# Reordering the norms between the first feed-forward part and the projections

## The diff under test

The first of the two residual additions of chunk 1 moves behind the last emptying of a down sum, next to the second. For chunks 2 and 3 the gate was multiplied on VectorE, block by block together with the root (`gate_blocks`), and the residual was added in one operation; now ScalarE multiplies the gate block by block (`weigh`, as for chunks 0 and 1), and VectorE multiplies by the root and adds, half by half (`divide`, `add_half`). ScalarE takes the roots of post chunks 2 and 3 earlier in its order, the root of pre chunk 1 ahead of the first rows of the projections and behind four gates. The means of pre chunks 2 and 3 stand earlier in TensorE's order: after position 2 instead of 6 in tile 3's first step, and in tile 4's second step instead of tile 5's first.

```diff
-    mean_after = {(0, 1, 7): (pre1, 1), (1, 0, 7): (post, 2), (1, 1, 7): (post, 3), (3, 0, 6): (pre1, 2), (5, 0, 2): (pre1, 3)}
+    mean_after = {(0, 1, 7): (pre1, 1), (1, 0, 7): (post, 2), (1, 1, 7): (post, 3), (3, 0, 2): (pre1, 2), (4, 1, 2): (pre1, 3)}
...
             post.square(act, 2)
             post.square(act, 3)
+            post.weigh(act, 2, A_HALF)
+            pre1.root(act, 1)
             rows_out(0)
-            pre1.root(act, 1)
             pre1.round_b(act, 1)
+            post.root(act, 2)
             pre1.round_a(act, 1)
-            post.root(act, 2)
+            post.weigh(act, 2, B_HALF)
+            post.root(act, 3)
             rows_out(1)
-            post.root(act, 3)
+            post.weigh(act, 3, A_HALF)
+            post.weigh(act, 3, B_HALF)
             residual_square(2)
             rows_out(2)
             pre1.root(act, 2)
...
             post.divide(dve, 1, A_HALF)
-            post.add_half(dve, 1, A_HALF)
             post.divide(dve, 1, B_HALF)
             normalised(0, lambda: evacuate(i, 1, 2))
             evacuate(i, 1, 3)
...
             evacuate(i, 1, 6)
             evacuate(i, 1, 7)
+            post.add_half(dve, 1, A_HALF)
             post.add_half(dve, 1, B_HALF)
             pre1.fold(dve, 1)
             normalised(1)
             pre1.low_parts_b(dve, 1)
+            post.invert(dve, 2)
             pre1.low_part_a(dve, 1)
-            post.invert(dve, 2)
-            post.gate_blocks(dve, 2, range(KB))
             dve.wait_ge(x_again[2], 16)
-            post.add(dve, 2)
+            for half in (A_HALF, B_HALF):
+                post.divide(dve, 2, half)
+                post.add_half(dve, 2, half)
             post.invert(dve, 3)
             pre1.fold(dve, 2)
-            post.gate_blocks(dve, 3, range(0, 4))
+            dve.wait_ge(x_again[3], 16)
+            post.divide(dve, 3, A_HALF)
+            post.add_half(dve, 3, A_HALF)
             normalised(2)
             pre1.low_parts_b(dve, 2)
-            post.gate_blocks(dve, 3, range(4, KB))
+            post.divide(dve, 3, B_HALF)
+            post.add_half(dve, 3, B_HALF)
             pre1.low_part_a(dve, 2)
-            dve.wait_ge(x_again[3], 16)
-            post.add(dve, 3)
             pre1.fold(dve, 3)
```

More of the change, by code:

```diff
@@ L406, in __init__ @@
         self.k, self.i, self.o, self.x, self.sq, self.ring, self.bank = k, i, o, x, sq, ring, bank
-        (self.squared, self.mean_done, self.rooted, self.inverted, self.gated, self.weighed, self.divided, self.x_ready) = [
-            k.sem(f"{name}_{n}") for n in ("squared", "mean", "rooted", "inverted", "gated", "weighed", "divided", "x_ready")]
+        (self.squared, self.mean_done, self.rooted, self.inverted, self.weighed, self.divided, self.x_ready) = [
+            k.sem(f"{name}_{n}") for n in ("squared", "mean", "rooted", "inverted", "weighed", "divided", "x_ready")]
     folds, fold, mean, root, invert = (), PreNorm.fold, PreNorm.mean, PreNorm.root, PreNorm.invert
@@ L415, in square @@
         act.activation(self.sq(c), self.o(c), ACT.Square).then_inc(self.squared, 1)
-    WEIGHED = 2
     def weigh(self, act, c, half):
@@ L432, in add_half @@
         dve.tensor_tensor(self.x(c)[:, half], self.x(c)[:, half], self.o(c)[:, half], ALU.add).then_inc(self.x_ready, 1)
[L434 to L442, removed]
     def added(self, eng, c):
```

## The computation

```python
def trunk_layer(x, mod, w, mixer_fn):
    def modulated(x, i):
        return rmsnorm(x, w['norm_pre'][i]) * (1 + mod[:, 3 * i + 1, None]) + mod[:, 3 * i, None]

    def residual(x, out, i, weight):
        return x + weight * mod[:, 3 * i + 2, None] * rmsnorm(out, w['norm_post'][i])

    x = residual(x, swiglu(modulated(x, 0), w['ffn_w1'][0], w['ffn_w3'][0], w['ffn_w2'][0]), 0, 0.5)
    mix, ctx_tensors = mixer_fn(modulated(x, 1))
    ...
```

## The kernel as it stood

| | us |
|---|---|
| median of 3 runs (1193.53 to 1216.0) | 1193.77 |
| the profiled execution's own time | 1193.94 |
| its span on the slowest core (the others from 1184.0) | 1192.1 |
| TensorE (matmul) busy | 1148.6 (96%) |
| VectorE busy | 729.9 (61%) |
| ScalarE busy | 389.8 (33%) |
| GpSimd busy | 120.0 (10%) |

### Profiler output for the unedited kernel

How to read it: one execution, slowest core, us unless ns; L and a number is a source line. 1 busy time by engine, 2 the same in 40 slices (tenths; PEclk the granted TensorE clock), 3 DMA queues, 4 the chain that set the end, 5 groups by cost and what they waited for, 6 DMA issues and landing times. The chain is left out here.

```text
span 1192.1 us, 15223 instructions; the slowest of 8 cores (1184.0 to 1192.1 us)
## 1 busy us (share of the span) xinstructions
PE 1148.6 (96%) x6152; PEld 993.1 (83%) x6152; DVE 729.9 (61%) x1261; ACT 389.8 (33%) x616; POOL 120.0 (10%) x85
## 2 busy tenths in 40 slices
PE   7999999999999999999999999989999897999995
PEld 7878888888888888888888888878998686899995
DVE  3876546574737556464647372678456676798962
ACT  4242211212111111121121112754353356687751
POOL 0000101010100101010101000330033321000000
PEclk8899999999999999999999999989988899999998
DMA  9903424242331514142423105020234013767950
GB/s 281 331 31 106 127 66 125 71 142 71 106 106 55 152 42 140 55 124 71 141 71 115 62 1 181 1 73 22 75 104 157 1 55 118 232 212 241 290 177 24
DMA packets 31706, 135.82 MB, mean 114 GB/s; under 512 B 4241, under 2 KB 6463, under 8 KB 25747
## 3 DMA queue, kind: packets, MB, share of 16 engines
q1 hardware_dynamic: 31635, 134.84, 36.6%
HBM read 133.68 MB, written 1.14 MB: 113 GB/s over the span
## 5 line engine op out<-in xcount | busy, mean ns | idle before, releaser
L217 PE MATMUL banks<-h_hi,f_hi 128*128 128x512 f32 x704 | 277.3, 394 | 1.5 <-DVE h_lo L395 1.5
L218 PE MATMUL banks<-h_lo,f_hi 128*128 128x512 f32 x704 | 275.6, 391 | 0.0
L219 PE MATMUL banks<-h_hi,f_lo 128*128 128x512 f32 x704 | 275.5, 391 | 0.0
L217 PEld LDWEIGHTS banks<-h_hi,f_hi 128*128 128x128 f32 x704 | 133.2, 189 | 31.0 <-DVE h_lo L395 2.6
L1579 DVE TENSOR_TENSOR f_act<-banks,f_act 128x512 f32<-128x512 f32 x44 | 30.4, 691 | 206.1 <-ACT f_act L1261 206.1
L219 PEld LDWEIGHTS banks<-h_hi,f_lo 128*128 128x128 f32 x704 | 133.2, 189 | 27.9
L218 PEld LDWEIGHTS banks<-h_lo,f_hi 128*128 128x128 f32 x704 | 133.4, 189 | 27.3
L217 PE MATMUL banks<-f_hid_hi,f_hi 128*128 128x512 f32 x352 | 138.6, 394 | 4.3 <-DVE acc L1598 4.3
L1598 DVE TENSOR_TENSOR acc<-banks,acc 128x512 f32<-128x512 f32 x160 | 108.4, 688 | 54.8 <-PE banks L219 54.7
L219 PE MATMUL banks<-f_hid_hi,f_lo 128*128 128x512 f32 x352 | 138.1, 392 | 0.0
L218 PE MATMUL banks<-f_hid_lo,f_hi 128*128 128x512 f32 x352 | 137.9, 392 | 0.0
(11 more groups left out here) (293 smaller groups left out, 1772.7 us busy)
## 6 DMA issues: line engine op xcount, KB each, us to landing
f_raw<-ffn SPq DMA_DIRECT2D x66, 512.0 KB, 4.9
ada<-w_ada SPq DMA_DIRECT2D x28, 1024.0 KB, 6.3
last_raw<-ffn SPq DMA_DIRECT2D x44, 512.0 KB, 5.0
last_raw<-ffn_down SPq DMA_DIRECT2D x16, 704.0 KB, 6.8
ada_first<-w_ada SPq DMA_DIRECT2D x8, 1024.0 KB, 24.7
pw_raw<-w_pw SPq DMA_DIRECT2D x12, 512.0 KB, 5.0
acc<-x SPq DMA_DIRECT2D x4, 1024.0 KB, 20.0
x<-x SPq DMA_DIRECT2D x4, 1024.0 KB, 13.5
```

The costliest lines, as they stand in the source:

```text
L217: pe.matmul(out, w_hi, x_hi, start=first, stop=False, **kw)
L218: pe.matmul(out, w_hi, x_lo, start=False, stop=False, **kw)
L219: return pe.matmul(out, w_lo, x_hi, start=False, stop=last, **kw)
```

## Forecast, written ahead of the run

TensorE was taken to bound the kernel, stopping only when VectorE is late; 6.3 us for the addition plus 0.4 at chunk 3 takes 1193.8 to about 1187, likeliest 1187.2 us, between 1183 and 1192.

## Timing with the edit

Faster: a run takes 0.72% less time than it did.

The changed kernel takes 0.9928 of the time before, with a 95% interval of 0.9915 to 0.9940: of 1193.77 us that is 8.6 us less (7.2 to 10.1). The runs that count lie between 1182.94 and 1183.99 us, and the profiled execution took 1183.96 us with a span of 1182.2 us on its slowest core, core 4.

What follows compares the result with a forecast made beforehand.

Steps and rivals of the forecast that it cites:

- The main cause: Last down blocks: chunk 1's residual addition beside GpSimd's splits delays emptying of down sums; moving it gains 6.3 us, clock included.
- The clock: Behind the 3.42 and 0.84 us waits in the down blocks: granted clock 0.66 over 10 us, counted within the 6.3 us.
- no gain at chunk 2: Projections: VectorE has chunk 2 ready late; TensorE waits 0.7, 0.9 and 1.3 us, so no gain is counted there.
- The 0.29 us, at chunk 3: Projections, chunk 3: a gain of 0.3 to 0.5 us, entered in the sum as 0.4 us.
- Gates and means: Projections: gates on ScalarE replace eight operations of 3.22 us, four halves a whole addition; earlier mean waits about 0.7 us.
- The other side: ScalarE's 16 more gates delay root and rounding of chunks 1 and 2 by 4 us each, clock falls; about 1196 us.

## Afterwards

### Why the prediction was right about the cause and short in the size

**The main cause, as predicted.** The forecast was that one residual addition on VectorE ran beside GpSimd's splits of the projection weights, held up the emptying of the down sums, and that moving it gives 6.3 us. With the addition moved alone, the stretch from the last eight down blocks to projection tile 0 fell to 15.7 us, as in the whole change, from 20.2 to 22.3 us, and the kernel took 0.9942 of the time before. The addition takes 4.47 us beside GpSimd and 1.22 elsewhere; with GpSimd's split started 2.9 us later and the addition left in its place, it took 1.23 us and the stretch 17.4 us on all eight cores. So the larger part of these 6.3 us is a conflict of two engines and the clock that the wait cost, and the smaller part, 1.7 us, is the place in VectorE's order, with 0.3 us of waiting for low parts that met the later split.

The trace of the kernel before shows the conflict in both directions. GpSimd's two splits started at 771.07 and 774.7 us; the shorter took 3.63 us. The addition has its start at 771.32 us and its end at 775.79, that is 1.1 us behind the end of the first split, and the second split took 4.55 us, 0.9 us more. The divisions, of which one input lies in PSUM, ran beside the splits in 1.21 us. ScalarE's rounding for the second split also ran beside the addition and was moved together with the split, but a VectorE addition of two tensors in SBUF took its usual 1.22 us beside ScalarE's squares (at 788.50 us after the change), and it is GpSimd's split that grew. The Trainium skill, SBUF — State Buffer, section "Who interferes with whom", has it that a VectorE instruction with two inputs in SBUF contends with a GpSimd instruction that reads SBUF, and that the port pair they share is an exclusive lock. This trace agrees, in the 4.47 us of the addition against the 1.21 us of the divisions.

**The clock, as predicted.** The forecast took the low clock behind the 3.42 us wait as part of that cost. Before, the slowest core ran at 0.66 of the clock from 780 to 790 us, with 0.50 (1.2 GHz) up to 786; after, at 1.00 (2.4 GHz). The waits add up to 4.26 us before and 0.88 after, 3.4 us of the 6.3; most of the other 2.9 us is matmuls at half the clock. Without the low clock, though, the next wait would have been longer: with the addition put back into the changed kernel, two cores kept 1.00 behind the same 3.41 us wait, then waited 1.64 us and still took 20.2 us for the stretch. So an estimate from these stretches puts the clock at 1.9 of the 6.3 us (22.09 against 20.2) and the late emptying at 4.4.

**The failed step: no gain at chunk 2.** The forecast let TensorE wait 0.7 us at the earlier mean of chunk 2, then 0.9 us for the second half of that chunk's channels and 1.3 us for the first, in all no less than the old waits of 1.98 and 0.34 us. So it counted nothing there, and 0.3 to 0.5 us in all for the projections. Measured were 0, 0 and 0.99 us, and the stretch of the projections, from tile 0 to VectorE's first emptying of the turned low-rank rows, fell from 74.75 to 72.59 us. The step that failed is the time at which VectorE and ScalarE have chunk 2 ready, which came from laying their operations one after the other. VectorE's timeline after the change has the folded squares (the partial sums that the mean is taken of) and the low parts of the second half, TensorE's the mean and the start of tile 4:

```profile
811.24 0.69 DVE L263 TENSOR_TENSOR n_sq<-n_sq 128x512 f32<-128x512 f32 x1
...
818.74 1.67 DVE L304 SCALAR_TENSOR_TENSOR h_lo<-acc,mod,h_hi 128x256 fp32r<-128x256 f32 x4
```

```profile
812.60 1.02 PE L274 MATMUL banks<-n_sq,mean 128*128 128x256 f32 x4
...
820.53 0.38 PE L217 MATMUL banks<-gkv_hi,h_hi 128*128 128x416 f32 x1
```

The squares were ready at 811.93 us, 0.67 us before TensorE came to the mean, and not 0.7 us behind it. From the start of the mean to the end of the second half it is then 7.8 us (to 820.41), and TensorE has 7.9 us of other work in between (to 820.53), so it does not wait. Before the change, the way from the mean to the second half was as long:

```profile
820.26 1.03 PE L274 MATMUL banks<-n_sq,mean 128*128 128x256 f32 x4
```

```profile
826.32 1.66 DVE L304 SCALAR_TENSOR_TENSOR h_lo<-acc,mod,h_hi 128x256 fp32r<-128x256 f32 x4
```

That is 7.7 us (820.26 to 827.98), but with the mean four positions later TensorE had only 5.8 us of work, and waited 1.98. So the earlier mean takes this wait away, as long as the squares are ready in time.

Why they were ready earlier than forecast shows in the starts. In the trace an independent operation starts a little before the listed end of the one ahead of it, as on the two engines after the change:

```profile
804.31 1.22 DVE L430 TENSOR_TENSOR x<-x,acc 128x1024 f32<-128x1024 f32 x1
805.46 1.21 DVE L426 TENSOR_TENSOR acc<-acc,banks 128x1024 f32<-128x1024 f32 x1
```

```profile
786.55 1.92 ACT L253 ACTIVATE n_sq<-x 128x2048 f32<-128x2048 f32 x1 [4.80 <-DVE x L430]
788.38 3.70 ACT L415 ACTIVATE n_sq<-acc 128x2048 f32<-128x2048 f32 x2
```

That is 0.07 and 0.09 us per step (804.31 + 1.22 - 805.46; 786.55 + 1.92 - 788.38). From the two additions of chunk 1 to chunk 2's folded squares, 29 operations follow one another on the two engines. Their listed durations sum to about 29.0 us, and the trace has 27.75 (784.18 to 811.93). The 1.3 us between are nearly the 1.4 us by which the forecast had the squares too late; that they are all of it is argued and not shown.

Of the 2.2 us that the projections gained, 1.6 are waits: 1.98, 0.34 and 0.29 us before, 0.99 after. The 0.29 us, at chunk 3, went as forecast; the rest of the 2.2 us was not broken down.

**Gates and means, not told apart in the forecast.** With the gates on ScalarE but the two means at their old places, tile 4 waited 1.98 us as before, and the projections took 75.6 us, with the clock falling behind that wait. With the means earlier but the gates on VectorE, TensorE waited 0.93 and 2.01 us at the means, and the projections took 75.3 us or more. Only both together, with the roots and halved additions that go with them, give the 72.6 us. Which of the gates, the roots and the halved additions makes chunk 3 ready in time was not tried.

**The other side did not come.** The forecast's way to a slower kernel was ScalarE's sixteen more gates delaying the roots, with the clock falling once more. The clock stayed at 1.00 in the down blocks and the projections on all eight cores. Gates did hold back one root, that of chunk 1: its mean ended at 791.82 us and the root began at 793.58, where before it followed the mean at once (797.22 and 797.26). TensorE did not wait at the tiles of chunk 1 all the same, and the root of chunk 2 again followed its mean at once (813.62 and 813.66).

In sum: 6.3 us forecast and measured for the addition, 0.4 forecast and 2.2 measured for the rest; 0.9945 forecast against 0.9928 (0.9915 to 0.9940).

### What to carry to other kernels

An operation that takes several times its usual duration in one place is worth a look at what the other engines do there: starting the other side 2.9 us later removed most of the cost here, and moving the operation behind the work that TensorE waited for removed more. A place in one engine's program and the readiness that another engine prepares for it have to move together; here, each alone left a wait of about 2 us. Where waits of a microsecond are forecast, lay out operations by the distance of their starts in the trace and not by their listed durations, and read off how long a chain takes that the change leaves as it is: the 7.7 us from the mean stood in the trace before.

### What the runs showed of the hardware beyond the forecast

- The conflict moves with the split: when it started later, four small VectorE operations with both tensors in SBUF took 2.73 us beside its second half instead of 1.66, while the split kept its 7.22 us.
- What a wait costs in clock differs from core to core. Before, the same 3.4 us wait left the stretch from the last eight down blocks to projection tile 0 at 20.2 us on cores 1, 2 and 3, where the clock was at 0.50 for about 3 us, and at 21.9 to 22.3 us on the others, where it was for 6 to 7; the first three then lost clock behind the 1.98 us wait of tile 4 (0.84 on average from 820 to 831 us, where cores 0, 4, 6 and 7 had 1.00), and core 5 lost it both times (0.88 there).
- Waits of 1.6 us in the down blocks, with GpSimd's split started later, cost no clock: 1.00 from 762 to 790 us and the same stretch within 0.01 us on all eight cores.
